# Feed-forward of a hybrid streaming encoder: gelu ahead of the next column's eviction, gating product ahead of the next convolution

## The diff under test

ScalarE's gelu of column jq-1 is issued at the head of column jq, ahead of the evictions of `a`, where it stood behind them. VectorE's gating product of column jq-1 is issued ahead of the convolution of column jq, where it stood behind it (and, at column 0, `yp_out` keeps its place behind the convolution). Nothing else differs.

```diff
@@ ScalarE, ffn
             for jq in range(NFF):
                 u = NFF * j + jq
+                if jq:
+                    gelu(t, jq - 1)
                 ap, fr = full_wait(ac, ("a", j, jq))
...
                 for sg in t["segs"]:
                     hf, c = divmod(sg["c0"] + sg["n"] - HC, hn)
                     ac.copy(out=ahist[:, jq, sg["sid"], :], in_=ap[:, hf, c:c + HC]).then_inc(fr, 1)
-                if jq:
-                    gelu(t, jq - 1)
             gelu(t, NFF - 1)
@@ VectorE, ffn
                 wd = [prm[:, P_WDW + jq * 3 + k:P_WDW + jq * 3 + k + 1] for k in range(3)]
+                if jq:
+                    gate(jq - 1)
                 freed(v, ("a", j, jq))
...
                 if jq == 0 and j + 1 < NM:
                     yp_out(mains[j + 1])
-                if jq:
-                    gate(jq - 1)
             gate(NFF - 1)
```

## The computation

```python
def conv_ffn(h, buf, w_ffn_up, w_dw, b_dw, w_ffn_down):
    up = h @ w_ffn_up                       # D_MODEL 1024 -> 2 * D_FF (2816)
    a, g = jnp.split(up, 2, axis=-1)
    ext = jnp.concatenate([buf.astype(a.dtype), a], axis=1)
    conv = ext[:, 0:L] * w_dw[0]
    for k in range(1, CONV_W):              # CONV_W 3
        conv = conv + ext[:, k:k + L] * w_dw[k]
    conv = conv + b_dw
    act = jax.nn.gelu(conv) * g
    return act @ w_ffn_down, ext[:, -(CONV_W - 1):]
```

## Where the time went without the edit

| | |
|---|---|
| time, median of 3 runs | 1511.41 us (1508.83 to 1517.12) |
| the profiled execution: its time, its span | 1506.84 us, 1505.3 us |
| PE busy | 1227.7 us, 82% |
| DVE busy, ACT busy | 751.1 us (50%), 626.1 us (42%) |
| waits of PE for the gating product (L1914) | 43.8 us, 43 times, longest 5.0 us |
| gelu (L1302, ACT), mean of one | 666 ns |
| convolution steps (L1922, L1925, DVE), mean of one | 764 ns each |
| gating product (L1914, DVE), mean of one | 695 ns |
| wait of PE at the second column, second tile | 4.05 us |
| the same, third tile | 5.01 us |
| third tile, last column: end of the convolution to start of the gelu | 0.16 us |

### One profiled run, no edit

One profiled execution on the slowest core, in us unless ns is written; L12 is line 12 of the kernel. 1 busy time (PEld: TensorE's weight loads), 2 busy tenths in 40 slices (PEclk: granted clock), 3 DMA queues, 4 the chain that ended last, 5 costly groups with the idle time before them and its releaser, 6 DMA issues.

```text
span 1505.3 us, 29299 instructions; the slowest of 8 cores (1486.7 to 1505.3 us)
## 1 busy us (share of the span) xinstructions
PE 1227.7 (82%) x10368; PEld 951.6 (63%) x10368; DVE 751.1 (50%) x1530; ACT 626.1 (42%) x1327; POOL 371.9 (25%) x472
## 2 busy tenths in 40 slices
PE   2989966719786899899959997998688989959993
PEld 0566634517674777668837775786466767837782
DVE  6766785382227452643455538335444372245513
ACT  3644423403353454334534543245366433344531
POOL 0769530541314000034320000344000013430003
PEclk9999977859897999989969998999799999969997
DMA  8796947458993999353313333433132343313331
GB/s 178 125 133 91 138 81 169 113 70 125 185 183 113 165 197 178 136 197 140 113 47 128 117 112 132 184 110 130 46 124 96 100 153 147 99 56 114 131 135 61
DMA packets 39774, 190.12 MB, mean 126 GB/s; under 512 B 9040, under 2 KB 9936, under 8 KB 25936
## 3 DMA queue, kind: packets, MB, share of 16 engines
q1 hardware_dynamic: 25984, 143.68, 28.7%
q0 software_dynamic: 13648, 44.57, 21.8%
HBM read 223.56 MB, written 39.65 MB: 175 GB/s over the span
## 4 chain that ended last, share of the span: by engine, by line
PE 55%; DVE 15%; issue 11%; ACT 6%; POOL 6%; DMA 5%; DVEq 0%; ACTq 0%; POOLq 0%; SPq 0%
PE ps L546 43%; ACT s_arena L1334 2%; DVE s_arena L1922 2%; DVE s_arena L1914 2%; PE ps L591 2%; PE ps L866 2%; DVE s_arena L1812 2%; POOL s_arena L2111 2%; DMA s_arena<-wsrc 2%; PE ps L613 2%; DMA s_wB<-wbf 2%; PE ps L864 1%; DMA s_wA<-wbf 1%; POOL s_arena L2018 1%; POOL s_arena L2019 1%
## 5 line engine op out<-in xcount | busy, mean ns | idle before, releaser
L546 PE MATMUL ps<-s_arena,s_wA 128*128 128x260 bf16 (+1 forms) x6784 | 846.8, 283 | 130.5 <-DVE s_arena L1914 43.8
L546 PEld LDWEIGHTS ps<-s_arena,s_wA 128*128 128x128 bf16 x6784 | 666.9, 100 | 285.6 <-issue 166.1
L2111 POOL TENSOR_TENSOR s_arena<-s_arena 128x520 f32<-128x520 f32 (+1 forms) x64 | 103.1, 1642 | 649.9 <-DVE s_arena L1846 649.9
L1854 DVE SCALAR_TENSOR_TENSOR s_arena<-s_arena,ps 128x520 f32<-128x520 f32 (+1 forms) x96 | 66.9, 697 | 213.7 <-ACT s_arena L1215 112.0
L1922 DVE SCALAR_TENSOR_TENSOR s_arena<-s_arena,s_prm 128x520 f32<-128x520 f32 (+1 forms) x88 | 67.2, 764 | 180.9 <-ACT s_ahist L1339 180.9
L1215 ACT ACTIVATE s_arena<-ps,s_hbias 128x520 f32<-128x520 f32 (+1 forms) x96 | 66.6, 696 | 191.5 <-PE ps L546 191.5
L1846 DVE SCALAR_TENSOR_TENSOR s_arena<-s_arena,s_prm,s_rstd 128x520 f32<-128x520 f32 (+1 forms) x64 | 81.5, 1320 | 99.2 <-ACT s_rstd L1084 98.7
L1322 ACT COPY s_arena<-s_ahist 128x2 f32<-128x2 f32 x132 | 21.1, 191 | 210.9 <-PE ps L546 209.2
L1061 ACT ACTIVATE s_sq<-s_arena 128x520 bf16<-128x520 f32 (+1 forms) x120 | 74.4, 634 | 20.6 <-POOL s_arena L2111 9.9
L1334 ACT ACTIVATE s_arena<-ps,s_prm 128x520 f32<-128x520 f32 (+1 forms) x132 | 81.2, 658 | 0.0
L1366 ACT COPY s_arena<-ps 128x520 f32<-128x520 f32 (+1 forms) x32 | 19.0, 594 | 133.0 <-PE ps L546 133.0
(11 more groups left out here) (240 smaller groups left out, 1561.3 us busy)
## 6 DMA issues: line engine op xcount, KB each, us to landing
s_wA<-wbf SPq DMA_DIRECT2D x84, 1024.0 KB, 5.0
s_wA<-wbf SPq DMA_DIRECT2D x32, 704.0 KB, 4.3
wbf<-wsrc POOLq DMA_DIRECT2D x21, 1024.0 KB, 21.5
s_wA<-xpre POOLq DMA_DIRECT2D x12, 1024.0 KB, 12.0
s_wB<-wbf SPq DMA_DIRECT2D x20, 512.0 KB, 6.4
s_arena<-xT SPq DMA_DIRECT2D x3, 2080.0 KB, 11.2
yT<-s_arena SPq DMA_DIRECT2D x3, 2080.0 KB, 7.3
wbf<-wsrc POOLq DMA_DIRECT2D x8, 704.0 KB, 39.2
```

The lines of the kernel that those rows point to most:

```text
L546: ins = pe.matmul(ap[:, hf, 0:hn], lh, rh[:, hf * hn:(hf + 1) * hn], start=kc == 0, stop=kc == kcn - 1)
L1854: v.scalar_tensor_tensor(out=halves(dst, t), in0=halves(tA[:, ot % 4, :], t), scalar=1.0, in1=ap[:, :, 0:hn], op0=ALU.add, op1=ALU.mult).t ...
L2111: po_.tensor_tensor(out=x[:, ot, 0:n], in0=x[:, ot, 0:n], in1=tf[:, u % 3, 0:n], op=ALU.add).then_inc(s_x2, 1)
```

## On the chip

Run time went down by 1.2%.

The changed kernel takes 1492.62 us (median of 10 runs, 1488.66 to 1505.97) against 1511.44 us (10 runs) for the kernel before: 0.9881 of it, 95% interval 0.9857 to 0.9904, so 18 us less.

The account below looks back on a forecast made before the run. TensorE was taken to bound the feed-forward, waiting for PSUM slots that gating products free. Terms -3.5 -3.5 +10 -1 -11.5 and the clock gave about -9.5 to -13; 9.4 was taken: 1502.0 us, 8 times in 10 between 1495.0 and 1512.0.

Parts of the forecast that it names:

- the cost of a new loop in the third tile: Third tile's feed-forward: loop of 4.97 us a column, 109.3 us less the lag, against 96.6, so 10 us lost.
- slow matmuls: Matmuls behind the second-column wait, at a lower clock: 1 to 2 us saved per tile, 3 to 4 in all.
- The long wait at the second column: TensorE's PSUM slot wait in three tiles goes: 3.6 to 4.4 us each, some 11.5 us in all.
- A loop: Feed-forward: GELU needs convolution, that its eviction, the next eviction that GELU; 3.87 us in the fourth tile, 3.66 of matmuls.
- the lag: Feed-forward: the loop may fall behind by about 2.9 us before TensorE feels it.
- 3.5 us were to be saved: Second and fourth tile: 22 columns take some 82 us, not 85.7, 3.5 saved in each; first tile, 1 saved.
- I take 9.4: Saving chosen from a sum of about 9.5 to 13 us, since part may come back as waits elsewhere.
- The way to a slower kernel: Feed-forward: lag not absorbed, each tile pays its whole loop, third tile's gaps lower the clock: 1516 us; slower by over 0.5%: 0.10.

## Looking back

### Why the prediction missed

The forecast was 1502.0 us, 9.4 us faster, in a range from 1495 to 1512; the change brought 18 us, to 1492.62. The direction and the mechanism held, the size did not: the cost of a new loop in the third tile was put at 10 us and measured 5.9, and 3 to 4 us of slow matmuls that the sum had counted as saved were taken out of it again.

The main cause of the outcome is one wait in each of three tiles. At the second column of the feed-forward TensorE waited 4 to 5 us for a PSUM slot that only the gating product of column 0 frees, and that product stood behind the eviction and convolution of column 1. With both moves made at that column alone the kernel took 0.9878 of the time of before (0.9841 to 0.9915, from two runs), as much as the whole change (0.9881); with both moves made at all other columns it took 0.9988 (0.9943 to 1.0033).

Below, "stage" is the feed-forward of a tile from its first convolution to its first down eviction, in the profiled runs, median of the eight cores. Step by step:

- The long wait at the second column was to go in three tiles, for 11.5 us, and 3 to 4 us of slow matmuls with it: right. From convolution 1 to convolution 2 the three tiles went from 9.36, 9.37 and 11.26 us to 4.61, 4.03 and 5.23: 16.1 us less.
- A loop was to appear (a gelu needs its convolution, that needs its eviction, and that now stands behind the previous gelu), 3.87 us long in tiles of 520 frames, 4.09 in the first and 4.97 in the third: right in kind, measured 3.82, 4.05 and 4.87. That the gelu's place makes it is shown: with the gelu moved alone the third tile goes at 4.87 us a column too, and the kernel takes 1.0050 of the time of before (1.0025 to 1.0075).
- TensorE was to be ahead of the loop by about 2.9 us at the end of a tile's columns (the lag): about right in two tiles. The time from the last convolution to the first down eviction shrank by 3.1, 2.9, 3.8 and 1.6 us.
- The loop was to cost the third tile 10 us: a step that failed, a term that was mis-sized. It was counted as 22 columns of 0.58 us each, less the lag of 2.9. Only 19 distances between convolutions grew, each by 0.51 us (4.36 to 4.87), 9.7 us, and the lag gave 3.8 back: 5.9 us lost. With both moves made at all columns but the second the stage of this tile grew by 6.6 us. With the second column's 6.0 us the stage came out even, 108.3 us before and 108.5 after, where the forecast had it about 4 us slower.
- 3.5 us were to be saved in the second and in the fourth tile and 1 in the first, apart from the second column: measured 4.1 and 3.1, and 2.3 in the first. Near; the loop came out 0.04 to 0.05 us a column shorter than forecast.
- "I take 9.4, since part may come back as waits elsewhere": the other step that failed. The terms came to 9.5 us without the slow matmuls and to 12.5 to 13.5 with them; the forecast took the end without them, so a term that is real was in effect put at nothing. What can have come back is small: in the down projections of the first tile about 2 us (median). TensorE's wait for weights grew by 6 us (mean of the cores), but on the slowest core 4.3 of its 10.3 us lay where the loop sets the pace anyway.
- The way to a slower kernel was that the lag could not be absorbed and that the short gaps of the third tile would lower the clock. Neither happened: with a wait of 1.11 us in every column the granted clock there was 1.00.

So the four stages lost 19.4 us where 9.4 were forecast: some 4 us from the loop's cost in the third tile, some 3.5 that had been left out of the sum, and the rest mostly in the first two tiles.

What was not seen is that the gelu's move, which makes the loop, was hardly needed. With the product moved alone the kernel took 0.9848 of the time of before (0.9804 to 0.9891). This interval overlaps that of both moves (0.9857 to 0.9904), so the times do not tell the two apart, but the four stages sum to 368.8 us against 375.8: the slot comes free 2.76 us after the eviction begins, which is inside TensorE's 3.58 us a column, and no loop arises. What mainly stays is the wait at the second column (4.2 us in the third tile), as the gelu of column 0 stands behind the eviction of column 1. A kernel with the gelu early at column 1 alone and the product early everywhere was not run.

The Trainium skill, "Perfetto Trace Analysis", section "Optimization Strategy", says that a gap repeating on the engine that should be saturated can mean that SBUF or PSUM lacks room for the next tile. This trace agrees as far as that the gaps of 0.47 us every second column of the fourth tile were waits for a PSUM slot. Here freeing the slot earlier took them away, with the same four slots: with the product moved alone, columns of the fourth tile follow each other at 3.58 us, not 3.91.

### What to carry to other kernels

When a matmul engine waits for a PSUM slot, find the instruction that frees it and ask what stands ahead of it on its own engine and on the engine that feeds it; moving only that instruction is the first thing to try, since each further move can close a loop (here gelu, eviction, convolution, gelu: 4.87 us against 3.76 of matmuls). It did not do everywhere: at the second column the product's own input came too late, and 4.2 us of the wait stayed until the gelu moved as well. Look at the first rounds of a loop apart from the steady ones: here one wait in each of three tiles was worth as much as the whole change. A wait of several us is worth more than its length where the granted clock falls with it: behind the wait of 5.01 us 64 matmuls took 9.84 us, 154 ns each, where the kernel after the change took 114 ns for each of them.

### What the runs showed of the hardware

TensorE's clock showed a level between 1.00 and 0.50. In the profiled run of after the cores 2 and 3 were granted 0.81 through the feed-forward of the first tile, while cores 0 and 5 had 1.00. The same window on core 2 and on core 0:

```profile
484.00:566.00 82.00, 82.00 (x614) 67.98 (x613) 43.47 (x59) 42.40 (x133) 6.46 (x10) 0.81 0.96 176
```

```profile
484.00:566.00 82.00, 75.60 (x670) 64.66 (x670) 44.60 (x62) 43.55 (x143) 6.56 (x10) 1.00 1.00 187
```

At 0.81 TensorE is busy all the time and issues 614 matmuls, not 670, and a column takes 4.24 us, not 4.05. The Trainium skill, "TensorE: Matmul & The Clock Gate", Part 1, "Seeing it yourself", tells of a peak-current limiter that takes a whole die to 13/16 of the clock (81.2%) once three of its cores run dense matmuls. The level agrees. The extent was narrower in the profiles: in all five that showed it, it lay on a pair of cores of a die (0 and 1, 2 and 3, or 6 and 7) while the other pair was not at that level, and the profile of before, the same matmuls on all cores, shows it nowhere. Whether it takes a whole die in other executions, no trace here shows.
